# Hybrid convolution and attention layer: early convolution bands, LayerNorm scaling on VectorE, an early exponential and bank-wise waits

## The edit

Four edits. The first four bands are built ahead of the rotary stage, and the wait for its last addition (s_add 32) moves from ahead of the first bias addition to that of group 13. The scaling of groups 3, 7 and 11, which GpSimd did, goes to VectorE, so that it scales all 16. ScalarE runs one exponential of a single column ahead of the wait for the first scores. The products by the values wait for the eviction of the pointwise projection's last block by pairs of banks (s_ya 14 for r = 0, s_ya 16 for r = 1) instead of for all of it ahead of the third step's scores.

```diff
@@ -129,8 +129,8 @@
     s_cst, s_xn, s_hT, s_u, s_t1, s_t2, s_wc, s_cv, s_lv, s_npd, s_ya, s_dr, s_red, s_res, s_out = [
         sem("dve_" + n) for n in ("const", "xn", "hT", "u", "t1", "t2", "wc", "conv", "lnstat", "norm", "ya", "drain",
                                   "red", "res", "out")]
-    s_mem, s_rs, s_add, s_cb, s_npp, s_sq, s_hrs, s_tail = [
-        sem("pool_" + n) for n in ("memset", "rs", "rope", "cb", "norm", "sq", "hrs", "tail")]
+    s_mem, s_rs, s_add, s_cb, s_sq, s_hrs, s_tail = [
+        sem("pool_" + n) for n in ("memset", "rs", "rope", "cb", "sq", "hrs", "tail")]
 
     SS1, RS1 = 0, 16
     LAMC = 40
@@ -147,13 +147,7 @@
     xv = x.rearrange("(b p j) d -> j b p d", j=NPH, p=128)
     ov = out.rearrange("(b p j) d -> j b p d", j=NPH, p=128)
     SLAB_VALUE = [16, 16, 16, 32, 32, 32, 48]
-    POOL_NORM = (3, 7, 11)
     neglam = small[:, LAMC + 5:LAMC + 6]
-
-    def norm_wait(g):
-        if g in POOL_NORM:
-            return s_npp, 2 * POOL_NORM.index(g) + 2
-        return s_npd, 2 * (g - sum(q < g for q in POOL_NORM)) + 2
 
 
     def prog_pe():
@@ -297,6 +291,8 @@
         def pv(g):
             r, p = g // NP, g % NP
             h, st = r // 8, r % 2
+            if p == 0 and r < 2:
+                pe.wait_ge(s_ya, 14 + 2 * r)
             if p == 0 and r >= 2:
                 pe.wait_ge(s_dr, 5 * (r - 1))
             pe.wait_ge(s_e, g + 1)
@@ -314,7 +310,6 @@
         pe.wait_ge(s_ya, 12)
         scores(0)
         scores(1)
-        pe.wait_ge(s_ya, 16)
         for g in range(NG_ITERS):
             if g + 2 < NG_ITERS:
                 scores(g + 2)
@@ -405,10 +400,11 @@
         for i in range(NT):
             act.wait_ge(s_pj, 97 + i)
             act.activation(out=Gt[:, i, :], in_=PA[:, i % 4, :], func=AF.Silu).then_inc(s_g, 1)
-            act.wait_ge(*norm_wait(i))
+            act.wait_ge(s_npd, 2 * i + 2)
             act.activation(out=sT[:, i, :], in_=cT[:, i, :], func=AF.Silu, scale=colv[:, LG + i:LG + i + 1],
                            bias=colv[:, LB + i:LB + i + 1]).then_inc(s_sil, 1)
 
+        act.activation(out=small[:, LAMC + 6:LAMC + 7], in_=colv[:, LG:LG + 1], func=AF.Exp, scale=0.0).then_inc(s_lam, 1)
         act.wait_ge(s_sil, NGR)
         for g in range(NG_ITERS):
             act.wait_ge(s_sc, g + 1)
@@ -493,6 +489,17 @@
                                      scalar=1.0, in1=PA[:, (2 * p + 1) % 4, :], op0=ALU.add,
                                      op1=ALU.mult).then_inc(s_u, 1)
 
+        def band(g):
+            if g >= 4:
+                dve.wait_ge(s_cm, g - 3)
+            dve.tensor_tensor(out=Wc[:, g % 4, :, :].rearrange("p b (q c) -> p (b q) c", c=32),
+                              in0=wtab[:, g, :].unsqueeze(2).to_broadcast([128, NBL * NPH, 32]),
+                              in1=half[:].unsqueeze(1).to_broadcast([128, NBL * NPH, 32]),
+                              op=ALU.mult).then_inc(s_wc, 1)
+
+        for g in range(4):
+            band(g)
+
         def rope_sin(n):
             dve.wait_ge(s_rot, n + 1)
             dve.tensor_tensor(out=rt2[:, n % 2, :], in0=PB[:, n % 2, :],
@@ -511,19 +518,10 @@
                               op=ALU.mult).then_inc(s_t1, 1)
         rope_sin(31)
 
-        def band(g):
-            if g >= 4:
-                dve.wait_ge(s_cm, g - 3)
-            dve.tensor_tensor(out=Wc[:, g % 4, :, :].rearrange("p b (q c) -> p (b q) c", c=32),
-                              in0=wtab[:, g, :].unsqueeze(2).to_broadcast([128, NBL * NPH, 32]),
-                              in1=half[:].unsqueeze(1).to_broadcast([128, NBL * NPH, 32]),
-                              op=ALU.mult).then_inc(s_wc, 1)
-
-        for g in range(4):
-            band(g)
-        dve.wait_ge(s_add, 32)
         for g in range(NGR):
             dve.wait_ge(s_cm, g + 1)
+            if g == 13:
+                dve.wait_ge(s_add, 32)
             dve.tensor_scalar(out=cT[:, g, :], in0=PB[:, g % 2, :], scalar1=colv[:, CB + g:CB + g + 1], scalar2=None,
                               op0=ALU.add).then_inc(s_cv, 1)
             if g + 4 < NGR:
@@ -534,14 +532,10 @@
         dve.scalar_tensor_tensor(out=lnn[:], in0=PB[:, 2, :], scalar=-1.0, in1=lnr[:], op0=ALU.mult,
                                  op1=ALU.mult).then_inc(s_lv, 1)
         dve.wait_ge(s_lv, 2)
-        n = 0
         for g in range(NGR):
-            if g in POOL_NORM:
-                continue
             dve.tensor_tensor(out=cT[:, g, :], in0=cT[:, g, :], in1=lnr[:], op=ALU.mult).then_inc(s_npd, 1)
-            dve.wait_ge(s_npd, n + 1)
+            dve.wait_ge(s_npd, 2 * g + 1)
             dve.tensor_tensor(out=cT[:, g, :], in0=cT[:, g, :], in1=lnn[:], op=ALU.add).then_inc(s_npd, 1)
-            n += 2
 
         dve.wait_ge(s_sga, 16)
         for et in range(4):
@@ -663,12 +657,6 @@
             if g >= 2:
                 pool.wait_ge(s_sm, g - 1)
             pool.tensor_copy(out=cb[:, g % 2, :], in_=cT[:, g, :]).then_inc(s_cb, 1)
-        pool.wait_ge(s_la, 3)
-        pool.wait_ge(s_lv, 2)
-        for i, g in enumerate(POOL_NORM):
-            pool.tensor_tensor(out=cT[:, g, :], in0=cT[:, g, :], in1=lnr[:], op=ALU.mult).then_inc(s_npp, 1)
-            pool.wait_ge(s_npp, 2 * i + 1)
-            pool.tensor_tensor(out=cT[:, g, :], in0=cT[:, g, :], in1=lnn[:], op=ALU.add).then_inc(s_npp, 1)
         pool.wait_ge(s_pw, 4)
         pool.dma_start(out=wout[:], in_=w_out.rearrange("p (ft d) -> p ft d", ft=8)).then_inc(d_wout, 16)
 
```

## The computation

```python
h = rmsnorm(x, norm_g)                       # x: (8, 2048, 1024)
p = h @ w_in                                 # a_val, a_glu, a_gate, q, k, v, b_gate (512 each)
u = a_val * sigmoid(a_glu)
u = depthwise_conv(u, conv_w) + conv_b       # width 31, centred, 512 channels
u = silu(layernorm(u, g, b))                 # over channels
y_a = (u @ w_pw + b_pw) * silu(a_gate)
q, k = rope(q), rope(k)                      # 4 heads, 2 x 64
w = softmax(q1 k1 / 8) - lam * softmax(q2 k2 / 8)
y_b = rmsnorm(w @ v, head_g) * 0.8 * silu(b_gate)
out = rmsnorm(x + concat(y_a, y_b) @ w_out, final_g)
```

## The kernel as it stood

| what | value |
|---|---|
| time, median of 3 runs | 621.59 us (620.21 to 623.08) |
| profiled execution: its own time | 624.59 us |
| profiled execution: span of its slowest core (core 0) | 623.5 us |
| spans of the 8 cores | 612.2 to 623.5 us |
| TensorE busy | 565.8 us (91%) |
| ScalarE busy | 371.9 us (60%) |
| VectorE busy | 244.5 us (39%) |
| GpSimd busy | 179.5 us (29%) |

### One profiled run, no edit

The page is one execution under the profiler, slowest core; times in us unless marked ns, Lnnn a source line. Parts: engine busy times, 40 slices in busy tenths (PEclk is TensorE's granted clock), DMA queues, the critical chain, the costliest instruction groups (busy, mean ns, idle before and its releaser), DMA issues.

```text
span 623.5 us, 13414 instructions; the slowest of 8 cores (612.2 to 623.5 us)
## 1 busy us (share of the span) xinstructions
PE 565.8 (91%) x4850; PEld 305.4 (49%) x4880; DVE 244.5 (39%) x402; ACT 371.9 (60%) x497; POOL 179.5 (29%) x186
## 2 busy tenths in 40 slices
PE   1785999999999899979899999999999999989884
PEld 0343444444444344434466666666666666644331
DVE  1554312100657798395612222222222222235556
ACT  2535211143323222466299999999999999954333
POOL 2223000000998676260002332333322222220000
PEclk9997999999999989999989999999999999999998
DMA  8796645141200080001550000000000000018884
GB/s 161 218 189 169 172 120 107 34 85 19 50 1 0 2 123 13 2 0 29 163 116 2 2 2 3 3 3 1 3 2 3 2 2 3 2 33 229 240 253 191
DMA packets 14671, 42.86 MB, mean 69 GB/s; under 512 B 2832, under 2 KB 6928, under 8 KB 13328
## 3 DMA queue, kind: packets, MB, share of 16 engines
q1 hardware_dynamic: 11056, 30.40, 16.4%
q0 software_dynamic: 3264, 11.54, 10.9%
q10 hardware_dynamic: 288, 0.07, 0.0%
HBM read 43.04 MB, written 8.39 MB: 82 GB/s over the span
## 4 chain that ended last, share of the span: by engine, by line
ACT 34%; PE 34%; DMA 12%; issue 8%; DVE 5%; POOL 4%; SPq 1%; ACTq 1%; DVEq 0%; POOLq 0%
ACT Eb L417 32%; PE PA L190 17%; PE PB L243 5%; DMA xs<-x 5%; DMA out<-rbuf 5%; POOL QT L649 4%; PE PA L197 3%; PE PA L342 3%; DMA lam<-lk 2%; DVE rbuf L599 1%; PE PA L278 1%; PE PB L278 1%; SPq L719 1%; DVE cT L543 1%; PE PB L307 1%
## 5 line engine op out<-in xcount | busy, mean ns | idle before, releaser
L417 ACT ACTIVATE Eb<-PA 128x1024 bf16<-128x1024 f32 x256 | 235.7, 1121 | 2.2 <-PE PA L291 2.0
L307 PE MATMUL PB<-Vg,Eb 128*128 128x129 bf16 x2048 | 162.1, 223 | 0.3 <-ACT Eb L417 0.3
L307 PEld LDWEIGHTS PB<-Vg,Eb 128*128 128x128 bf16 x2048 | 117.6, 98 | 55.0 <-issue 54.9
L190 PE MATMUL PA<-hT,wsl 128*128 128x512 bf16 x628 | 142.5, 379 | 1.5 <-ACT thb L384 0.8
L291 PE MATMUL PA<-QT,KT 64*128 64x256 bf16 x1024 | 101.6, 273 | 3.0 <-DVE hT L551 2.6
L190 PEld LDWEIGHTS PA<-hT,wsl 128*128 128x128 bf16 x640 | 62.1, 98 | 76.1 <-issue 1.8
L197 PE MATMUL PA<-wsl,hT 128*128 128x512 bf16 x249 | 60.6, 392 | 9.2 <-DMA wsl<-w_in 3.4
L564 DVE RECIPROCAL small<-PB 128x4 f32<-128x4 f32 x32 | 5.8, 183 | 159.2 <-PE PB L307 151.1
L342 PE MATMUL PA<-wout,hT 128*128 128x512 bf16 x250 | 56.3, 379 | 6.2 <-DVE rbuf L593 5.9
L678 POOL TENSOR_TENSOR at_t<-at_o 128x512 f32<-128x512 f32 x16 | 16.6, 1040 | 153.0 <-DVE at_o L572 153.0
L291 PEld LDWEIGHTS PA<-QT,KT 64*128 64x128 bf16 x1024 | 36.4, 93 | 31.8 <-issue 5.1
(11 more groups left out here) (77 smaller groups left out, 512.8 us busy)
## 6 DMA issues: line engine op xcount, KB each, us to landing
xs<-x SPq DMA_DIRECT2D x32, 512.0 KB, 6.2
out<-rbuf SPq DMA_DIRECT2D x16, 512.0 KB, 5.7
wsl<-w_in POOLq DMA_DIRECT2D x7, 1024.0 KB, 12.9
u<-uT SPq DMA_DIRECT2D x32, 64.0 KB, 2.0
wpw<-w_pw POOLq DMA_DIRECT2D x4, 512.0 KB, 11.2
wout<-w_out POOLq DMA_DIRECT2D x1, 2048.0 KB, 15.2
cosT<-c_cos SPq DMA_DIRECT2D x1, 1024.0 KB, 13.5
sinT<-c_sin SPq DMA_DIRECT2D x1, 1024.0 KB, 20.8
```

The source lines that it names most:

```text
L190: ins = pe.matmul(PA[:, g % 4, :], lhsT=wsl[:, slot, dt, col * 128:(col + 1) * 128], rhs=hT[:, dt, tc * 512:(tc + 1) * 512], start=(dt == ...
L307: ins = pe.matmul(PB[:, 2 * st + q2, j * 256:j * 256 + 129], lhsT=Eb[:, g % 3, j, kp * 256 + q2 * 128:kp * 256 + (q2 + 1) * 128], rhs=Vg[: ...
L417: act.activation(out=Eb[:, g % 3, :, :], in_=PA[:, 2 * (g % 2):2 * (g % 2) + 2, :], func=AF.Exp, scale=0.125).then_inc(s_e, 1)
```

## Measured

New time over old: 0.9876, so faster.

The changed kernel takes 614.77 us (median of 4 runs), the kernel before 621.96 us beside it: a ratio of 0.9876 with a 95% interval of 0.9835 to 0.9916, or 7.7 us (5.2 to 10.3). One of the four executions was disturbed on one half of the chip (666.36 us); the ratio and the 7.7 us leave it out, and the two medians, with it, differ by 7.2 us.

What follows compares the result with a forecast made beforehand. Bound taken: hand-overs where TensorE, busy 91% of the span, stands still for another engine. Gains of 2.8 (convolution) + 3.8 (LayerNorm) + 2.5 (attention) = 9.1 us gave 612.5 us, range 608.5 to 616.0.

Steps and rivals of the forecast that it cites:

- the scaling: LayerNorm, gate projection: VectorE alone takes 1.4 us a group, under TensorE's 1.73, so all 16 groups fit; gain 3.8 us.
- the convolution's start: First convolution product right behind the last rotary product, clock perhaps kept up: 1.5 to 3.1 us gained, 2.8 taken.
- the attention: Attention's start: eviction half hidden and table already loaded, 1.3 us; up to 2.4 more from the clock; 2.5 taken.
- the shorter stops: TensorE's waits shrink: first convolution product 1.5 us earlier, and 1.3 us gained at the attention's start.
- the clock at the convolution: If the shorter stop keeps the clock up, the convolution's fourth group starts near 223.8 instead of 226.91.
- only moves earlier: The attention behind its start is paced by ScalarE and merely shifts earlier; no gain of its own was counted.
- The way to the other side: LayerNorm: VectorE with 16 groups falls behind, 4.2 us more, and both clock drops stay: 623 us; chance of slower 0.02.

## Review

### Why the prediction was right

The forecast was 612.5 us (608.5 to 616.0), a gain of 9.1 us; measured were 614.77 us, and by the ratio a gain of 7.7 us (5.2 to 10.3). The three parts came out at 3.7 us for the scaling (3.8 forecast), 3.1 in the median and 2.5 in the mean of the cores for the convolution's start (2.8), and 2.2 in the median and 1.5 in the mean for the attention (2.5). That is 9.0 us by medians and 7.7 by means. The mechanisms of the scaling and of the shorter stops held on every core, that of the clock at the convolution on five of eight. That the slowest core's time lies so near is in part luck, because it also holds stages that no edit touches, whose length scatters by as much: the start of the rotary stage alone came at 150 to 155 us on the cores of the changed kernel.

**The main cause is the scaling of the LayerNorm on VectorE alone.** It takes 3.7 us out of the stage between the convolution and the pointwise projection on every core (32.58 to 28.84 us), more than any other edit and nearly the forecast's own number. The step was that GpSimd and VectorE working side by side slow each other, and that VectorE alone keeps up with TensorE. Both were shown: with GpSimd given six idle multiplications at that time, which nobody waits for, VectorE's operations went from 0.69 back to 1.57 and 1.75 us and the stage to 33.9 us; with the scaling edit alone on the kernel before, the stage took the same 28.8 us, and the kernel 617.97 us against 620.29, a gain of 2.5 us (1.7 to 3.4). So the stage's whole gain was not seen in the slowest core's time, and by that time alone the scaling's share of the 7.7 us is not shown. The Trainium skill has the rule on the page GPSIMD Engine Reference, section 1. Specifications: GpSimd shares its SBUF interfaces with VectorE, with contention where VectorE's instruction has two SBUF inputs. These are such instructions, and the trace agrees, 0.69 against 1.57 to 1.75 us.

**The attention's start was right in size and in kind.** The forecast gave 2.5 us: 1.3 for the shorter stop, the rest for the clock. From the first scores to the first drain, VectorE's reading of the first finished block of value products, the median fell from 11.84 to 9.14 us, 2.7 us. The shorter stop needs both edits: without the early exponential the first drain came at 10.41 us at the earliest, with the single wait for the last block's eviction at 10.49.

**The convolution's start was a little over-sized in the mean.** The step that failed in part is that the shorter stop keeps the clock up. The forecast took 2.8 us of a possible 3.1. The stop did shrink, from 2.47 to 1.09 us, worth 1.4 us on all cores; but on three of eight cores the clock dropped all the same and the 1.7 us of the clock were not gained, which leaves 2.5 us in the mean. With the bands put back behind the rotary stage the kernel took 613.46 us against 621.02 of the kernel before, 7.1 us less (5.8 to 8.4), so that in the time this edit's part of the measured gain was not shown at all.

**What the forecast did not have are longer and more frequent stops of TensorE early in the attention.** Five of eight cores show one of 0.6 to 4.2 us while the 2 MB of output weights arrive; in the kernel before two cores do, of 0.86 and 1.14 us. Each ends 1.3 to 1.9 us after a 16 KB transfer of the queue that the trace calls instruction has landed, so TensorE was waiting, by this reading, for its own instructions. On the slowest core of the profiled execution the stop is 4.17 us, with a drop of the clock behind it: its first drain came at 14.44 us instead of 9.14. With that load issued about 156 us later, the transfer ahead of these steps came 8.2 to 10.8 us behind the first scores instead of 11.9 to 15.8 (the seven cores other than the slowest), no core had such a stop, and the attention took 242.1 us in the mean of the cores instead of 243.6. The forecast that the attention "only moves earlier" was wrong there: it now reaches the place of the later stop 16.7 us behind the first scores, where the kernel before took 18.2 or more, and the load, issued at the same 0.7 us, leaves the instructions less time.

The way to the other side, VectorE falling behind with all 16 groups, did not come: VectorE needed 1.4 us a group, TensorE 1.73.

### What to carry to other kernels

Elementwise work shared out between VectorE and GpSimd can cost more than it saves: compare the mean duration of the same VectorE operation while GpSimd works and while it does not, before counting the groups taken over. Where an engine is held by two waits that end at nearly the same time, taking away one brings little; look for what the next instruction waits for once the first is gone, and take both. A large load that is needed late is better not issued where TensorE has just been made faster: here its transfers held up the instructions, and moving it took the stops away, though one run did not show a shorter time. When a stop is put down to issue, compare it with the transfers of the instruction queue. A gain of a few us in a stage has to be read stage by stage on all cores, by median and by mean, because the slowest core's time scatters by as much.

### What the runs showed of the hardware that was not expected

The clock behaved differently behind two stops of nearly the same length. At the attention, behind a stop of 1.05 us, the first drain came at 9.13 to 9.14 us, without a step at the low clock, on 29 of 32 cores (the changed kernel, and those with GpSimd busy, with the bands behind, and with the late load); on the other three a stop for issue (0.34, 1.71 and 4.17 us) lay ahead of that drain. At the convolution, behind a stop of 1.09 us, the stage took 39.2 us on 21 of 40 cores and 40.9 us on 19. There the stop of 1.09 us follows another of 0.78 us, with one product between. Both hold on all 40 cores alike, so why the clock fell on one half of them and not on the other no run shows. The stretches of the changed kernel from the beginning of the convolution show both (busy time and count by engine, then the granted clock, transfers and GB/s), core 1 and then core 0:

```profile
212.00:220.00 8.00, 7.74 (x29) 3.19 (x29) 3.92 (x5) 1.26 (x2) 6.67 (x8) 0.79 0.71 106
...
217.00:225.00 8.00, 7.75 (x36) 3.52 (x37) 5.54 (x6) 1.89 (x3) 7.26 (x9) 1.00 0.47 57
```

Core 1 has a mean of 0.79, part of the time at 1.2 GHz, and 29 products in 7.74 us; core 0 stays at 1.00, that is 2.4 GHz, and has 36.
